# First token block of a hybrid SSM trunk: activations multiplied raw, token factors applied to the products

## The edit

Block 0's chunks are turned by TensorE as they land, unscaled, and copied to `h_hi` and `h_lo` in two halves of 256 tokens. Their squares, one root for all four chunks and the diagonal come later; the product of ones with the diagonal is issued inside the second product unit, which now does its w_lo products last, as the first did. ScalarE copies the row of factors to SBUF (`rms_row`). For every unit of block 0, VectorE multiplies the product in PSUM by that row into `cbuf`, and ScalarE makes its scaled copy from `cbuf`; the bank is free after VectorE's read. The `dt` products of block 0 are scaled on VectorE. The first weight load goes between the second and third chunk of x, the loads of the head parameters after the third unit's weights, and `wdt` is made ahead of the first convolution.

```diff
-    put_before(first[0], ("heads",))
-    put_before(first[1], ("wdt",))
+    put_before(first[0], ("wdt",), ("x_row",))
+    put_before(first[2], ("heads",))
...
-    for c in range(NC):
-        order += [("x_square", 0, c), ("x_root", 0, c), ("x_scale", 0, c), ("x_chunk_tr", c)]
-    order += [("split", 0)] + [("x_tr", 0, k) for k in range(KT)] + [("split", k) for k in range(1, LEAD)]
+    for half in range(2):
+        for c in (2 * half, 2 * half + 1):
+            order += [("x_chunk_tr", c)] + [("x_square", 0, c)] * (half == 0)
+        order += [("split", 0)] * (half == 1) + [("x_tr", 0, k, half) for k in range(KT)]
+    order += [("split", 1), ("x_square", 0, 2), ("x_square", 0, 3), ("x_root", 0), ("x_diagonal", 0)]
+    order += [("split", k) for k in range(2, LEAD)]
...
+        def x_turned(k, half):
+
+            at = (k % 2) * (T // 2)
+            return bank[half * KT // 2 + k // 2][:, at:at + T // 2]
...
+            if kind == "project" and args[0] == 0:
+                return raw_read, args
...
                     for c in range(NC):
+                        if c == 2:
+                            sp.dma_start(w_raw[0][:], units[UNIT_ROW[unit_key(UNITS[0])]]).then_inc(w_loaded[0], 16)
                         sp.dma_start(xin[:, c], xb[0, c]).then_inc(x_in[c].sem, 16)
...
-                    act.wait_ge(x_psum.sem, x_psum.at(b, k))
-                    act.activation(h_hi[b % 2][:, k], bank[X_BANKS[k]][:], ACT.Copy, scale=ng[:, k:k + 1])\
+                    act.wait_ge(x_psum.sem, x_psum.at(b, k | 1, half))
+                    act.activation(h_hi[b % 2][:, k, cols], x_turned(k, half), ACT.Copy, scale=ng[:, k:k + 1])\
                         .then_inc(x_hi.sem, 1)
+                elif kind == "x_row":
+                    act.wait_ge(spread_psum.sem, spread_psum.at(0))
+                    act.activation(rms_row[:], bank[SPREAD_BANK][:], ACT.Copy).then_inc(rms_row_full, 1)
...
-                        act.activation(buf[:, TAPS - 1:], src[:], ACT.Copy)
+                        if b == 0:
+                            act.wait_ge(raw_read.sem, raw_read.at(b, g, t))
+                            src = buf[:, TAPS - 1:]
+                        else:
+                            act.activation(buf[:, TAPS - 1:], src[:], ACT.Copy)
                         act.activation(dst[:], src[:], ACT.Copy, scale=tap[TAPS - 1])\
                             .then_inc(cbuf_full.sem, 1)
...
-                elif kind == "x_scale":
-                    b, c = args
-                    dve.wait_ge(x_root.sem, x_root.at(b, c))
-                    link(dve.reciprocal(rqx[:, c:c + 1], rrx[:, c:c + 1]))
-                    dve.wait_ge(x_in[c].sem, x_in[c].at(b))
-                    dve.tensor_scalar(xin[:, c], xin[:, c], rqx[:, c:c + 1], None, ALU.mult)\
-                        .then_inc(x_scaled.sem, 1)
...
+                    if b == 0:
+
+                        rms = per_head(rqx[:], HEADS)
+                        dve.tensor_tensor(v, src[:, :, 0], rms, ALU.mult)
+                        link(dve.tensor_tensor(e, src[:, :, 1], rms, ALU.mult))
+                        link(dve.tensor_tensor(v, v, all_chunks(dtb), ALU.add))
+                        link(dve.tensor_tensor(v, v, e, ALU.add))
...
+                    if b == 0:
+
+                        dve.wait_ge(rms_row_full, 1)
+                        dve.wait_ge(unit_done.sem, unit_done.at("project", b, g, t))
+                        dve.tensor_tensor(buf[:, TAPS - 1:], bank[BANK["project", b, g, t]][:], rms_row[:], ALU.mult)\
+                            .then_inc(raw_read.sem, 1)
+                        dve.wait_ge(raw_read.sem, raw_read.at(b, g, t))
                     dve.wait_ge(cbuf_full.sem, cbuf_full.at(b, g, t))
...
-                if stage == UNITS[0]:
+                if stage in UNITS[:2]:
...
+                        if stage == UNITS[1] and k == 4:
+                            pe.wait_ge(x_diagonal.sem, x_diagonal.at(0))
+                            pe.matmul(bank[SPREAD_BANK][:], ones[:], spread[:], start=True, stop=True)\
+                                .then_inc(spread_psum.sem, 1)
...
-                    pe.wait_ge(x_scaled.sem, x_scaled.at(0, c))
+                    pe.wait_ge(x_in[c].sem, x_in[c].at(0))
                     for k in range(KT):
-                        last = pe.transpose(bank[X_BANKS[k]][:, chunk(c)], xin[:, c, k * P:(k + 1) * P], ident[:])
-                        if c == NC - 1:
+                        last = pe.transpose(x_turned(k, c // 2)[:, chunk(c % 2)], xin[:, c, k * P:(k + 1) * P], ident[:])
+                        if c % 2:
                             last.then_inc(x_psum.sem, 1)
```

More of the change, by code:

```diff
@@ L77 @@
 Y_OFF_BANK = (4, 5)
-X_BANKS = tuple(range(KT))
 SPREAD_BANK = 6
@@ L330, in build @@
         state = sb("state", [P, GROUPS, GC])
+        state_late_at = base[0]
         state_late = sb("state_late", [P, GC])
+        rms_row = sb("rms_row", [P, T], at=state_late_at)
         x_at = base[0]
@@ L518, in build @@
         x_meansq = sig("x_meansq", stages("x_root"))
-        x_scaled = sig("x_scaled", stages("x_scale"))
+        raw_read = sig("raw_read", [s for s in CONVS if s[0] == 0])
+        rms_row_full = semaphore("rms_row_full")
         first_lo = sig("first_lo", stages("x_tr"))
@@ L560, in build @@
         x_psum = sig("x_psum", stages("x_tr"))
-        spread_psum = sig("spread_psum", stages("x_spread"))
+        spread_psum = sig("spread_psum", BLOCKS)
         dt_psum = sig("dt_psum", BLOCKS)
@@ L592, in lo_done @@
         def lo_done(b, k):
-            done = x_lo if b else first_lo
-            return done.sem, done.at(b, k)
+            return (x_lo.sem, x_lo.at(b, k)) if b else (first_lo.sem, first_lo.at(b, k, 1))
         def all_chunks(row):
@@ L646, in _ @@
                     row = UNIT_ROW[unit_key(stage)]
+                    if k == 0:
+                        continue
                     if again(stage):
@@ L669, in _ @@
                     if b == 1:
-                        sp.wait_ge(x_psum.sem, x_psum.at(0, KT - 1))
+                        sp.wait_ge(x_psum.sem, x_psum.at(0, KT - 1, 1))
+                        sp.wait_ge(squares.sem, squares.at(0, NC - 1))
                     else:
@@ L774, in _ @@
                         if c == 0:
-                            act.wait_ge(x_root.sem, x_root.at(*((b - 1,) if b > 1 else (0, NC - 1))))
+                            act.wait_ge(x_root.sem, x_root.at(b - 1))
                         act.wait_ge(rows_x_in[c % 2].sem, rows_x_in[c % 2].at(b, c))
@@ L790, in _ @@
                 elif kind == "x_root":
-                    part = slice(args[1], args[1] + 1) if args[0] == 0 else slice(0, NC)
                     act.wait_ge(x_meansq.sem, x_meansq.at(*args))
-                    act.activation(rrx[:, part], ssx[:, part], ACT.Sqrt).then_inc(x_root.sem, 1)
+                    act.activation(rrx[:], ssx[:], ACT.Sqrt).then_inc(x_root.sem, 1)
                 elif kind == "x_tr":
-                    b, k = args
+                    b, k, half = args
+                    cols = slice(half * T // 2, (half + 1) * T // 2)
                     act.wait_ge(par_in, 16)
-                    act.wait_ge(x_psum.sem, x_psum.at(b, k))
-                    act.activation(h_hi[b % 2][:, k], bank[X_BANKS[k]][:], ACT.Copy, scale=ng[:, k:k + 1])\
+                    act.wait_ge(x_psum.sem, x_psum.at(b, k | 1, half))
+                    act.activation(h_hi[b % 2][:, k, cols], x_turned(k, half), ACT.Copy, scale=ng[:, k:k + 1])\
                         .then_inc(x_hi.sem, 1)
+                elif kind == "x_row":
+                    act.wait_ge(spread_psum.sem, spread_psum.at(0))
+                    act.activation(rms_row[:], bank[SPREAD_BANK][:], ACT.Copy).then_inc(rms_row_full, 1)
                 elif kind == "x_parts":
@@ L1068, in _ @@
                 elif kind == "x_root":
[L1069 to L1072, removed]
-                elif kind == "x_scale":
-                    b, c = args
-                    dve.wait_ge(x_root.sem, x_root.at(b, c))
-                    link(dve.reciprocal(rqx[:, c:c + 1], rrx[:, c:c + 1]))
-                    dve.wait_ge(x_in[c].sem, x_in[c].at(b))
-                    dve.tensor_scalar(xin[:, c], xin[:, c], rqx[:, c:c + 1], None, ALU.mult)\
-                        .then_inc(x_scaled.sem, 1)
+                    dve.wait_ge(squares.sem, squares.at(args[0], NC - 1))
+                    dve.tensor_scalar(ssx[:], ssx[:], 1.0 / DM, EPS, ALU.mult, ALU.add).then_inc(x_meansq.sem, 1)
                 elif kind == "x_tr":
-                    b, k = args
+                    b, k, half = args
+                    cols = slice(half * T // 2, (half + 1) * T // 2)
                     dve.wait_ge(par_in, 16)
-                    dve.wait_ge(x_hi.sem, x_hi.at(b, k))
-                    dve.scalar_tensor_tensor(h_lo[b % 2][:, k], bank[X_BANKS[k]][:], ng[:, k:k + 1],
```

(20 more changed lines are left out.)

## The computation

```python
def rms_norm(x, g):
    y = x * lax.rsqrt(jnp.mean(x * x, axis=-1, keepdims=True) + EPS)
    return y * g

h = rms_norm(x, norm_g[i])                      # (2048, 1024)
proj = h @ w_in[i]
z, xbc, dt_raw, u, z_pool, g_a, g_b = jnp.split(proj, split_idx, axis=-1)
xbc = jax.nn.silu(causal_depthwise_conv(xbc, conv_w[i], conv_b[i]))   # 4 taps
x_ssm, b_ssm, c_ssm = jnp.split(xbc, [D_INNER, D_INNER + SSM_GROUPS * D_STATE], axis=-1)
dt = jax.nn.softplus(dt_raw + dt_bias[i])
y_a = ssd_chunked(x_ssm, dt, -jnp.exp(a_log[i]), b_ssm, c_ssm)
# gate, group norm, pooling branch, merge, output projection, residual, embedding, final norm
```

## The kernel as it stood

| | before |
|---|---|
| median of 3 runs | 906.57 us (905.24 to 906.71) |
| the profiled execution's own time | 903.08 us |
| its span, slowest core (all: 892.0 to 901.3) | 901.3 us |
| TensorE (PE) busy | 861.4 us, 96% |
| VectorE (DVE) busy | 587.5 us, 65% |
| ScalarE (ACT) busy | 516.3 us, 57% |
| GpSimd (POOL) busy | 420.0 us, 47% |
| mean granted TensorE clock, per core | 0.991 to 0.996 |

### One profiled run, no edit

How to read it: one execution, slowest core, us unless ns; L and a number is a source line. 1 busy time by engine, 2 the same in 40 slices (tenths; PEclk the granted TensorE clock), 3 DMA queues, 4 the chain that set the end, 5 groups by cost and what they waited for, 6 DMA issues and landing times.

```text
span 901.3 us, 13089 instructions; the slowest of 8 cores (892.0 to 901.3 us)
## 1 busy us (share of the span) xinstructions
PE 861.4 (96%) x4732; PEld 735.0 (82%) x4732; DVE 587.5 (65%) x1074; ACT 516.3 (57%) x771; POOL 420.0 (47%) x518
## 2 busy tenths in 40 slices
PE   5899999999999999999989899999999998999994
PEld 4678888778888888888878889988888998999883
DVE  4669988548967757967679659658855935422127
ACT  6586656466646675646464664555466445344573
POOL 2547861001310001310136428716842887899994
PEclk9999999999999999999999999999999999999998
DMA  8764638865447555444544543573463344665551
GB/s 237 261 214 140 187 97 259 255 232 184 142 140 267 187 201 187 140 140 151 161 146 141 191 149 120 167 248 115 151 224 122 123 139 153 204 213 180 178 180 47
DMA packets 50896, 157.15 MB, mean 174 GB/s; under 512 B 4848, under 2 KB 13456, under 8 KB 50832
## 3 DMA queue, kind: packets, MB, share of 16 engines
q1 hardware_dynamic: 40160, 144.74, 49.4%
q10 hardware_dynamic: 10672, 11.57, 4.3%
HBM read 144.72 MB, written 11.57 MB: 173 GB/s over the span
## 4 chain that ended last, share of the span: by engine, by line
PE 74%; DMA 9%; ACT 5%; DVE 5%; POOL 3%; issue 3%; ACTq 1%; SPq 1%; DVEq 0%
PE bank L1403 22%; PE bank L1405 21%; PE bank L1404 21%; DMA lo_scratch<-w_lo 4%; POOL w_lo L722 3%; PE bank L1547 3%; DMA w_raw<-in_units 2%; DMA xrows<-in_x 2%; PE bank L1581 1%; PE bank L1608 1%; DVE sg L1376 1%; ACTq L901 1%; DMA xin<-in_x 1%; ACT w_hi L768 1%; ACT junk L751 1%
## 5 line engine op out<-in xcount | busy, mean ns | idle before, releaser
L722 POOL TENSOR_TENSOR w_lo<-w_raw,w_hi 128x256 fp32r<-128x256 f32 x456 | 373.0, 855 | 232.6 <-ACT w_hi L768 232.3
L1403 PE MATMUL bank<-h_hi,w_hi 128*128 128x512 f32 (+2 forms) x920 | 337.4, 367 | 3.3 <-ACT conv_out L857 1.7
L1405 PE MATMUL bank<-h_hi,w_lo 128*128 128x512 f32 (+2 forms) x920 | 329.4, 358 | 0.0
L1404 PE MATMUL bank<-h_lo,w_hi 128*128 128x512 f32 (+2 forms) x920 | 329.0, 358 | 0.0
L1403 PEld LDWEIGHTS bank<-h_hi,w_hi 128*128 128x128 f32 x920 | 174.6, 190 | 28.8 <-ACT conv_out L857 2.9
L1405 PEld LDWEIGHTS bank<-h_hi,w_lo 128*128 128x128 f32 x920 | 174.3, 189 | 25.9
L1404 PEld LDWEIGHTS bank<-h_lo,w_hi 128*128 128x128 f32 x920 | 174.8, 190 | 22.5
L1163 DVE SCALAR_TENSOR_TENSOR conv_out<-cbuf,par,conv_out 128x512 f32<-128x512 f32 x160 | 127.2, 795 | 69.6 <-ACT conv_out L857 64.5
L768 ACT ACTIVATE w_hi<-w_raw 128x1024 fp32r<-128x1024 f32 x114 | 120.1, 1058 | 77.9 <-DMA w_raw<-in_units 75.7
L731 POOL TENSOR_TENSOR h_lo<-xch,h_hi 128x256 fp32r<-128x256 f32 x48 | 42.7, 909 | 235.4 <-ACT h_hi L803 235.4
L863 ACT ACTIVATE conv_out<-conv_out,par 128x512 f32<-128x512 f32 x80 | 57.8, 722 | 84.2 <-DVE conv_out L1167 83.8
(11 more groups left out here) (235 smaller groups left out, 1232.0 us busy)
## 6 DMA issues: line engine op xcount, KB each, us to landing
w_raw<-in_units SPq DMA_DIRECT2D x114, 512.0 KB, 4.1
w_again<-in_units SPq DMA_DIRECT2D x60, 512.0 KB, 3.9
w_lo<-lo_scratch SPq DMA_DIRECT2D x60, 512.0 KB, 5.0
lo_scratch<-w_lo SPq DMA_DIRECT2D x20, 512.0 KB, 5.4
xch<-in_x_channels SPq DMA_DIRECT2D x12, 512.0 KB, 10.4
xrows<-in_x ACTq DMA_DIRECT2D x12, 512.0 KB, 7.0
m<-acs_scratch ACTq DMA_DIRECT2D x8, 512.0 KB, 7.3
xin<-in_x SPq DMA_DIRECT2D x4, 512.0 KB, 7.0
```

The source lines that it names most:

```text
L722: last = pool.tensor_tensor(w_lo[s][:, part], w_raw[s][:, part], w_hi[s][:, part].bitcast(F32), ALU.subtract)
L1403: pe.matmul(dst, lh, rh, start=start, stop=False)
L1404: pe.matmul(dst, lh, rl, start=False, stop=False)
L1405: return pe.matmul(dst, ll, rh, start=False, stop=stop)
```

## Forecast, written ahead of the run

The prediction took the kernel to be bound by TensorE almost everywhere, with VectorE also full while block 1 is normalised. Its sum was 906.6 - 3.9 (opening) + 8.4 (VectorE's round) = 911.1 us, predicted as 911 us, between 903 and 916 us.

## On the chip

Slower: a run takes 2.4% more time than it did.

The changed kernel takes 927.54 us (median of 5 runs, 925.39 to 930.33) against 905.85 us before (905.0 to 906.71): ratio 1.0238, 95% interval 1.0215 to 1.0261, or 21.6 us more. The profiled execution took 926.22 us; its slowest core spans 924.5 us (all cores 914.7 to 924.5).

The account below looks back on a forecast made before the run.

Parts of the forecast that it names:

- Step 1: In the opening: with scaling out of the chain, halves and earlier wdt, the dt product starts about 3.9 us before 31.20.
- Step 2: While block 1 is normalised: VectorE takes 1.4 us more per unit, 11.4 us over eight, less 3 us contention: 8.4 us lost.
- Step 3: Before and after the eight units that norm block 1: VectorE has room, so the sum holds no loss there.

## Review

### Why the prediction was wrong

The prediction said 911 us (903 to 916); the kernel takes 927.54. The direction was right, and so was the mechanism for the eight units in which VectorE has nothing left; two other steps failed. Below, a turning is the moment when TensorE starts to transpose a convolved tile, counted from the first tile of block 0; it serves to compare two traces.

**What the time was lost to.** The main cause is VectorE's new place in the first token block, where it multiplies every product by the token factors and then frees the product's bank: 19.4 of the 21.6 us. With block 1's load moved behind the fifth weights the kernel stays 17.4 us over the kernel before; with the multiplication by the token factors left out as well it is 2.0 us under it (ratio 0.9978), so VectorE's part is 19.4 us. It splits, by kernels that add the parts one by one: 4.4 us for the added 0.69 us of work per unit (ratio 1.0027 against 0.9978), 7.8 us for the product bank being freed by VectorE in the order of its own queue (1.0113 against 1.0027; ScalarE then also makes one copy of the product and not two), 7.2 us for the trip to ScalarE and back inside the round (1.0192 against 1.0113). The late load is the remaining 4.2 us. Every step is a difference of two ratios whose intervals are 0.2 to 0.3% wide to each side, so a part is known to about 3 us. The traces give the same sum and share it otherwise: from the 6th to the 17th turning, on the median of eight cores, the kernel without any of the three takes 78.5 us, that with the work 86.2, with work and release 91.2 and with all three 98.3, so the work costs 7.7 us there, the release 5.0 and the trip 7.1. So the three parts are of about one size, and their order is not known. The size of a part also depends on what is still in place: without the multiplication the same late load cost 8.6 us (1.0073 against 0.9978) and not 4.2, perhaps because a TensorE that VectorE holds up anyway hides part of a stall; no run tested that.

**Step 1, the opening's gain of 3.9 us: failed.** The prediction took the activations to be ready earlier and TensorE to keep that lead. The first part of it is there: the dt product starts at 27.36 us instead of 31.20. The prediction took what stands behind it for granted. Block 1's load waits for the last squares of block 0, which the change puts behind the weight split; the load is issued at 20.26 us where it was 16.20, and the fifth unit's weights stand behind its 2 MB in the same queue. ScalarE waits for them until 34.84 us, copies the dt rows only behind that, at 38.45, and TensorE stands 7.82 us. At the first turning, where 3.9 us of gain was counted, the changed kernel is 5.9 us behind. With the load moved it is 0.6 us behind. With the multiplication out as well the whole kernel gains 2.0 us (the interval goes from 4.3 us of gain to 0.4 us of loss), and at the sixth turning the median of its cores has no lead left (74.4 and 74.6 us in two traces, 74.5 before): TensorE waits 2.0 us for the dt rows, which ScalarE reaches after the second unit's copies, and ScalarE begins the first unit's copies at 26.66 us and not at 23.84, behind the copy of the row of factors.

**Step 2, VectorE's round in the eight units that also norm block 1: right.** Predicted were 1.4 us more per unit, 11.4 us in all, less 3 us for less contention with GpSimd, so 8.4 us. The change adds 1.64 us per unit (0.69 of work, 0.95 of waiting), and from the first to the last of the eight operations that norm block 1 VectorE takes 52.4 us and before 43.9, so 8.5 more. From the 6th to the 13th turning TensorE loses 7.2 us of it. The relief is there in its size too: the pair of long operations that opens the convolution took 1.54 to 2.44 us before, 1.91 on the average, and takes 1.54 in all eight units now, which is 3.0 us. With the wait for ScalarE taken out it is 2.04 again. The Trainium skill ("SBUF — State Buffer", "SBUF: two separate sides") says that VectorE operations with two SBUF inputs and GpSimd operations that read SBUF lock each other out for the length of an instruction. The trace agrees: the last tap of the convolution takes 1.30 us beside GpSimd's splits and 0.74 us without them, while operations that read a PSUM bank keep their 0.69 to 0.73 us.

**Step 3, "before and after these units VectorE has room": failed, and it is the larger miss.** The prediction put nothing into its sum for them. VectorE had room on the average, and the queue had none where it mattered. Two stretches behind the eight units cost 12.7 us: the changed kernel is 12.2 us behind at the 13th turning, 19.0 at the 14th and 24.9 at the 17th. First, the dt product of block 1 waits for its last input. In the timelines of VectorE, ScalarE, GpSimd and TensorE:

```profile
132.04 0.73 DVE L1116 SCALAR_TENSOR_TENSOR xch<-xch,par,bank 128x512 f32<-128x512 f32 x1
...
135.07 0.72 ACT L881 ACTIVATE conv_out<-cbuf,par 128x512 f32<-128x512 f32 x1 [2.80 <-DVE cbuf L1189]
...
136.22 0.61 ACT L823 ACTIVATE h_hi<-xch 128x512 fp32r<-128x512 f32 x1
...
136.91 1.79 POOL L748 TENSOR_TENSOR h_lo<-xch,h_hi 128x256 fp32r<-128x256 f32 x2 [2.71 <-ACT h_hi L823]
...
138.75 0.80 PE L1539 MATMUL bank<-h_hi,wdt 128*128 128x512 f32 x1 [4.14 <-POOL h_lo L748]
```

In the kernel before the same two ends of the path are these, and TensorE did not wait:

```profile
117.17 0.73 DVE L1100 SCALAR_TENSOR_TENSOR xch<-xch,par,bank 128x512 f32<-128x512 f32 x1
...
122.22 0.50 PE L1501 MATMUL bank<-h_hi,wdt 128*128 128x512 f32 x1
```

From the end of VectorE's operation to the product it is 6.0 us (132.8 to 138.75) and was 4.3. Most of these 1.7 us is the trip (with the added work alone the path takes 4.7): ScalarE cannot round the last k tile of block 1 before it is through with the convolution of the unit before, and that now waits for VectorE. The other 2.5 us of the wait are what VectorE has fallen behind TensorE in the eight units: with the added work alone, and no wait of ScalarE for a multiplication, the product still waits 2.5 us and the stretch costs 4.2 of the 6.8. Second, the softplus series of block 1 is a chain of small VectorE operations, and the read that frees the bank stands behind it. In the changed kernel:

```profile
161.17 2.36 DVE L1147 SCALAR_TENSOR_TENSOR dtw<-dtw,dtw 128x128 f32<-128x128 f32 x6
...
166.87 0.69 DVE L1189 TENSOR_TENSOR cbuf<-bank,rms_row 128x512 f32<-128x512 f32 x1
167.61 0.50 PE L1434 MATMUL bank<-h_hi,w_hi 128*128 128x512 f32 x1 [4.02 <-DVE cbuf L1189]
```

In the kernel before, ScalarE emptied the bank in the middle of that series:

```profile
140.10 0.58 ACT L856 ACTIVATE cbuf<-bank 128x512 f32<-128x512 f32 x1
140.58 0.68 ACT L857 ACTIVATE conv_out<-bank,par 128x512 f32<-128x512 f32 x1
140.59 1.39 DVE L1123 SCALAR_TENSOR_TENSOR dtw<-dtw,dtw 128x128 f32<-128x128 f32 x3
```

With the same VectorE work but the bank freed by ScalarE, the series costs 0.3 us; with the bank freed by VectorE it costs 5.0 without the trip and 5.9 with it.

**The clock, left out of the sum.** Behind each of the three long waits (7.8, 4.1 and 4.0 us) TensorE ran for a while at 1.2 instead of 2.4 GHz. The window from 30 to 45 us was granted 0.67, that from 135 to 150 us 0.77 and that from 165 to 180 us 0.89, where the kernel before has 1.00. Two windows of the changed kernel and one of the kernel before (length; PE, PEld, DVE, ACT, POOL busy; clock, DMA share, GB/s):

```profile
40.00:42.00 2.00, 2.00 (x6) 1.52 (x6) 1.88 (x7) 0.55 (x2) 0.00 (x0) 0.50 0.96 379
...
140.00:142.00 2.00, 2.00 (x6) 1.52 (x6) 1.76 (x4) 0.01 (x1) 2.00 (x3) 0.50 0.00 0
```

```profile
30.00:45.00 15.00, 13.04 (x60) 10.43 (x61) 10.61 (x30) 11.12 (x16) 4.77 (x7) 1.00 0.66 229
```

From the dt transposes to the first turning it took 8.8 us (39.08 to 47.85) and before 6.0 (35.96 to 41.94), from the start of block 1's dt product to the next turning 11.8 us and before 9.3. These 2.8 and 2.5 us are no part of the waits; behind the third wait it is 1.9 us (5.9 lost, 4.0 of them the wait). That a wait is followed by time at half rate is also what the Trainium skill says ("TensorE: Matmul & The Clock Gate", "HAM oscillation — how this bites in real kernels"), and here the trace agrees: matmuls that take 0.39 us elsewhere take 0.63 us behind the wait.

### What to carry to other kernels

Leave the release of a product bank with an engine that reaches it early: an engine's room on the average says nothing of the place where the release stands in its queue, and a chain of small operations ahead of it becomes a wait of the matmuls. When work is moved later, look for everything that waits for its signal, loads above all, and for what is queued behind those loads. A hand-over to a second engine and back in the middle of a round leaves the first engine idle for the second's whole operation (here 0.95 us a round, 0.40 of it lost in the end), even where that second engine is half idle.

### What the runs showed of the hardware that was not expected

- An operation of 0.72 us on ScalarE between two of VectorE leaves VectorE idle for 0.94 to 0.95 us, unit after unit.
- Taking that idle time out gave back 0.40 us of the 0.95 per round (7.49 to 7.09 on the average of the rounds), because VectorE's operations met GpSimd's more often: the pair of taps went from 1.54 to 2.04 us on the average of eight units.
- With the load moved and the multiplication out, TensorE waits 2.0 us in the opening on all eight cores, and behind it five cores were granted less than the full clock (0.73 and then 0.84 in windows of 4 us on the slowest) and three kept 1.00; in another execution of the same kernel it was three and five. In the kernel before, with waits of 1.7 to 2.2 and 0.7 to 1.0 us in the same place, three of eight fell. So a single core's trace does not tell whether such a wait costs clock.
